# A mixture-of-experts tail in a hybrid decoder kernel: stored rows gathered during the last pair of blocks, the last pair's rows combined on chip

## The chip, the cores and the metric

The kernel runs as one program on one core of a Trainium2 chip. The metric is the device time of one execution in microseconds; of the kernel before there are three runs. The profile is of one further execution.

## The reference

One decoder layer over 512 tokens of width 1024, all in float32. First a mixer with two branches (an RWKV-7 recurrence and a Mamba-2 scan) with a residual; then a hierarchical mixture of experts with a residual; then a final RMSNorm. Only the part from the experts on is touched by the change:

```python
# h = RMSNorm(x), 512 tokens; 32 experts in 4 groups of 8
g_p, g_idx = top_k(softmax(h @ w_rg + b_rg), 1)          # one group
e_p, e_idx = top_k(softmax(logits of that group), 2)     # two experts in it
weights = g_p * e_p / sum(e_p)
hid = silu(xblk @ w_e1[e]) * (xblk @ w_e3[e])            # 1024 -> 512, per expert
y_expert = hid @ w_e2[e]                                  # 512 -> 1024
x = x + sum over the two chosen experts of weight * y_expert
out = RMSNorm(x) * final_g
```

Each token goes to two experts, so there are 1024 assignments. The reference pads the assignments of each expert to blocks; how they are blocked does not change the result.

## The kernel before

Each engine has its own program (SP, GpSimd, ScalarE, VectorE, TensorE), and they meet by semaphores. There is no planner: the order of the work is written out by hand. The mixer takes the first 1210 us or so. Then come the output product of the mixer, the router, and the experts.

**Router.** For each of four tiles of 128 tokens VectorE picks the group and the two experts (`select`, L1381 to L1405), TensorE adds up ranks (`ranks`), and VectorE turns these into the row of each assignment, `r_i` (L1432 to L1448). Rows are grouped in blocks of 64, one block for each of 32 experts and further blocks for experts with more than 64 rows. A table of the tokens in each block, `toks_i`, is a product of two one-hots: `oh_lo` (the row within its block) and `oh_hi` (the block, times the token's number), L1449 to L1458. A row without an assignment gets token 0. The weights of the two experts of a token, `sm[10]` and `sm[11]`, come a little later (L1472 to L1480). The normed rows lie in DRAM in `h2_d`.

**Experts.** Blocks are worked in pairs `i`, block `w = 2i + u`, in a loop whose end `last_pair` is read from `item_i`. SP loads w1, w3 and w2 of an expert (2 MB each) into slot `u` of `arena`, as soon as the products of block `w - 2` have been done with that slot (L439 to L443). GpSimd gathers the 64 rows of a block by an indirect DMA into `xs_sb[u]` (L567) and stores the block's result from `y_out[u]` to `ys_d` (L599). TensorE's order for block `w` is: transposes of the rows of block `w+1` (`rows_in_block`), wait for the gated hidden of `w`, its transposes, first products of `w+1` (`first_products`, w1 into the lower and w3 into the upper 64 partitions of two banks), second products of `w` (w2, in two halves of 512). ScalarE does silu of `w` (L864), the copy of the transposed rows of `w+1` (L858), the copy of the transposed hidden (L868) and the left half of y (L873). VectorE does the gate (L1491) and the right half of y (L1497).

**End.** VectorE waits until all stores and row gathers have landed and releases GpSimd (L1506), which gathers for each token tile and each of the two choices 128 rows of `ys_d` by `r_i` into `arena` (L614, eight gathers, the last four each behind an addition). VectorE adds each, times its weight, to `x1_tok` (L1513). Then the final norm of each tile: sum of squares on ScalarE (L883), root (L885), reciprocal and scaling on VectorE (L1520, L1521), and SP writes the tile out (L480). `ys_d` is zeroed early in the kernel by 25 transfers of 0.5 MB, five in each turn of five of the loop over the pairs of heads (L393).

Of the kernel before, what the change touches and what calls it, by code (L numbers as in the profile page):

```python
# [4 lines left out]
F32 = mybir.dt.float32  # L5
# [5 lines left out]
P = 128  # L11
D_MODEL = 1024
SEQ = 512
# [25 lines left out]
XS_ROWS = (MAX_BLOCKS + 2) * BLOCK  # L39
ZERO_PAIRS = 5  # L40
SLOTS = 52
ZERO_TILES = XS_ROWS // P // ZERO_PAIRS
# [6 lines left out]
def hybrid_block_kernel(nc, a, out):  # L49

    ctx = ExitStack()
    with ctx:
# [56 lines left out]
        ys_d = nc.dram_tensor("ys_d", [XS_ROWS, D_MODEL], F32, kind="Internal").ap()  # L109
        h2_d = nc.dram_tensor("h2_d", [SEQ, D_MODEL], F32, kind="Internal").ap()  # L110
# [3 lines left out]
        def w_cols(mat, kt0, col):  # L114
# [99 lines left out]
        sq_row = k6(D_MODEL)  # L214
        k8 = taker(ring_t)
# [7 lines left out]
        sm = [k8(TILES) for _ in range(12)]  # L223
# [7 lines left out]
        oh_lo = k8(2 * TILES * BLOCK).rearrange("p (n s) -> p n s", n=2 * TILES)  # L231
        oh_hi = k8(2 * TILES * SLOTS).rearrange("p (n w) -> p n w", n=2 * TILES)
# [8 lines left out]
        toks_i = ctx.enter_context(nc.sbuf_tensor("toks_i", [P, SLOTS], I32))  # L241
        cur_i = [ctx.enter_context(nc.sbuf_tensor(f"cur_i{u}", [P, 1], I32))[:, :] for u in range(2)]
# [3 lines left out]
        xs_sb = [k7(D_MODEL)[0:BLOCK] for _ in range(2)]  # L246
        xgT = k7(KT * BLOCK).rearrange("p (k s) -> p k s", k=KT)
        silu_hi = k7(EXPERT_FF)[BLOCK:2 * BLOCK]
        hid = k7(EXPERT_FF)[0:BLOCK]
        hidT = k7(FT * BLOCK).rearrange("p (k s) -> p k s", k=FT)  # L250
        y_out = [k7(D_MODEL)[0:BLOCK] for _ in range(2)]

        y_rows = [arena[:, n * D_MODEL:(n + 1) * D_MODEL] for n in range(2 * TILES)]

        (head_norm, head_act, k_ready, kb_rk, lorac_ready, dve_done_e, ginit_ready, x_in) = (
            sem(n) for n in "head_norm head_act k_ready kb_rk lorac_ready dve_done_e ginit_ready x_in".split())
        (rows_in, dtw_in, zeros_ready, ys_zeroed, idx_ready, masks_ready, sumsq_ready, ms_ready) = (
            sem(n) for n in "rows_in dtw_in zeros_ready ys_zeroed idx_ready masks_ready sumsq_ready ms_ready".split())
# [26 lines left out]
        (w3_in1, w2_in0, w2_in1, xb_in0, xb_in1, xg_tr, xg_ready, h13_mm) = (  # L285
            sem(n) for n in "w3_in1 w2_in0 w2_in1 xb_in0 xb_in1 xg_tr xg_ready h13_mm".split())
        (silu_ready, hid_ready, hid_tr, hidT_ready, y2_mm, ycopy_a, ycopy_b, yst0) = (
# [57 lines left out]
        def _(sp):  # L345
# [43 lines left out]
            with sp.Fori(1, 1 + ZERO_PAIRS) as c:  # L389
                load_pair(c)  # L390
                for n in range(ZERO_TILES):
                    row0 = (c - 1) * ZERO_TILES * P + n * P
                    sp.dma_start(ys_d[bass.ds(row0, P), :], zero_tile).then_inc(ys_zeroed, 16)  # L393
# [1627 lines left out]
```

## Time and profile before

| what | us |
|---|---|
| median of three runs | 1887.62 |
| lowest and highest | 1881.76, 1893.14 |
| the profiled execution's own time | 1886.27 |
| its span, first to last instruction | 1884.6 |
| busy in the span: TensorE, VectorE, ScalarE, GpSimd | 1642.9, 760.8, 398.1, 154.8 |

The mean granted clock of TensorE is 0.938 of full speed. Full speed is 2.4 GHz, and the other level that occurs, 0.50, is 1.2 GHz. The page's forty slices are 47 us each. The last twelve or so are the expert stage: there TensorE's busy share falls from 9 to 7 or 8 tenths, and the DMA engines' share rises to 9, with 375 to 409 GB/s; the last slice has 151 GB/s. TensorE is also called PE, VectorE DVE, ScalarE ACT and GpSimd POOL; PEld are TensorE's weight loads; a line number such as L1497 is the line of the kernel that issued the instruction, and many matmuls go through one helper, L1536. One float32 matmul shows as two records.

### The profile page before, as it was taken

The page shows a single profiled execution, that of the slowest core. Times are in us where ns is not written, and L with a number is a line of the kernel's source. Part 1 is how long each engine was busy: PE and PEld are TensorE (multiplying, and loading weights), DVE is VectorE, ACT ScalarE, POOL GpSimd, SP SyncE. Part 2 cuts the span into 40 slices and gives each one's busy share as a digit, 9 for nine tenths or more (in the row PEclk, how much of TensorE's full clock was granted, in tenths as well). Part 3 has the DMA queues.
Part 4 walks back from the last instruction along what each step waited for, and adds up shares of the span by engine and source line. Part 5 has one row for each costly group of instructions (what it writes and reads, how often), then busy time and mean ns, then how long its engine had stood idle before and what let it go on. Part 6 is the DMA issues. An engine that isn't in the chain of part 4 may idle for free.

```text
span 1884.6 us, 19120 instructions
## 1 busy us (share of the span) xinstructions
PE 1642.9 (87%) x6936; PEld 865.0 (46%) x6936; DVE 760.8 (40%) x1366; ACT 398.1 (21%) x595; POOL 154.8 (8%) x180
## 2 busy tenths in 40 slices
PE   6999999999998999999699999995788778887872
PEld 3477667766773544444344444453333333333330
DVE  4777787778664656564700000044101110111104
ACT  3323323332313242333200000011101110111101
POOL 0000000000000201010100000000001110111002
PEclk9999999999999999999899999997888998889986
DMA  4310221011103232222022222714999999999994
GB/s 130 111 68 23 89 89 67 22 33 34 34 23 101 72 96 85 71 89 73 17 78 78 78 78 73 265 62 176 375 394 403 407 393 393 397 409 399 399 365 151
DMA packets 143630, 315.53 MB, mean 167 GB/s; under 512 B 8930, under 2 KB 117708, under 8 KB 130796
## 3 DMA queue, kind: packets, MB, share of 16 engines
q1 hardware_dynamic: 136540, 291.41, 42.6%
q0 software_dynamic: 7008, 23.60, 3.6%
q8 instruction: 21, 0.34, 0.1%
q14 instruction: 13, 0.11, 0.0%
q10 hardware_dynamic: 48, 0.07, 0.0%
HBM read 289.30 MB, written 25.76 MB: 167 GB/s over the span
## 4 chain that ended last, share of the span: by engine, by line
PE 71%; DMA 17%; DVE 7%; issue 2%; ACT 2%; SPq 1%; POOL 0%; DVEq 0%; ACTq 0%; POOLq 0%
PE bank L1536 68%; DMA arena<-in_w_e 16%; PE bank L1639 1%; DVE ymT L1116 1%; PE bank L1602 1%; DVE arena L1056 1%; DVE arena L1320 1%; DVE arena L1231 0%; DVE arena L1257 0%; DVE arena L1254 0%; SPq L470 0%; DMA arena<-in_x 0%; PE bank L1783 0%; DVE arena L1299 0%; DVE ymT L1322 0%
## 5 line engine op out<-in xcount | busy, mean ns | idle before, releaser
L1536 PE MATMUL bank<-arena,ymT 128*64 128x512 f32 (+2 forms) x2816 | 551.3, 488 | 67.8 <-DMA arena<-in_w_e 58.2
L1536 PE MATMUL bank<-hT,ring 128*128 128x512 f32 x1312 | 591.1, 600 | 9.6 <-DVE arena L1231 7.5
L1536 PEld LDWEIGHTS bank<-arena,ymT 128*64 128x64 f32 (+1 forms) x2816 | 289.9, 170 | 314.7 <-issue 293.3
L1536 PEld LDWEIGHTS bank<-hT,ring 128*128 128x128 f32 x1312 | 243.7, 191 | 294.4 <-issue 290.3
L1536 PE MATMUL bank<-arena 128*64 128x128 f32 (+4 forms) x1144 | 202.3, 386 | 33.8 <-DVE arena L1265 12.3
L1497 DVE COPY ymT<-bank 64x512 f32<-64x512 f32 x32 | 22.2, 693 | 463.2 <-PE bank L1536 463.2
L1536 PEld LDWEIGHTS bank<-arena 128*64 128x64 f32 (+2 forms) x1144 | 124.8, 179 | 116.7 <-issue 54.8
L1536 PE MATMUL bank<-ymT,ring 128*128 128x512 f32 x256 | 111.2, 592 | 0.0
L873 ACT ACTIVATE ymT<-bank 64x512 f32<-64x512 f32 x32 | 18.9, 591 | 425.0 <-PE bank L1536 425.0
L1342 DVE TENSOR_TENSOR arena<-arena,bank 128x512 f32<-128x512 f32 x8 | 5.5, 689 | 252.0 <-PE bank L1536 252.0
L1536 PE MATMUL bank<-const,ymT 64*128 64x64 f32 x128 | 29.6, 314 | 56.4 <-DVE ymT L1491 49.5
L1536 PEld LDWEIGHTS bank<-ymT,ring 128*128 128x128 f32 x256 | 48.6, 190 | 61.2 <-issue 61.2
L1231 DVE SCALAR_TENSOR_TENSOR arena<-bank,const,arena 128x511 f32<-128x511 f32 (+2 forms) x72 | 52.8, 747 | 28.6 <-ACT arena L770 26.4
L1116 DVE TENSOR_TENSOR arena<-ymT,bank 128x512 f32<-128x512 f32 x64 | 44.0, 688 | 45.5 <-PE bank L1536 45.3
L1536 PEld LDWEIGHTS bank<-const,ymT 64*128 64x128 f32 x128 | 20.4, 199 | 87.0 <-DVE ymT L1491 54.5
L817 ACT ACTIVATE arena<-bank 128x512 f32<-128x512 f32 x16 | 9.6, 597 | 236.9 <-PE bank L1536 236.9
L599 POOL DMA_DIRECT2D ys_d<-ymT x32 | 18.2, 568 | 473.6 <-DVE ymT L1497 473.6
L1536 PE MATMUL bank<-ygT,ring 128*128 128x512 f32 x128 | 57.0, 598 | 0.0
L538 POOL TENSOR_TENSOR arena<-arena 128x1024 f32<-128x1024 f32 x12 | 28.0, 2346 | 307.8 <-ACT arena L778 214.5
L1070 DVE TENSOR_TENSOR ymT<-bank,const 128x512 f32<-128x512 f32 x64 | 39.7, 683 | 15.5 <-PE bank L1536 13.1
L504 POOL TENSOR_TENSOR arena<-arena 128x512 f32<-128x512 f32 x8 | 10.6, 1326 | 417.2 <-DVE arena L1021 417.2
L1491 DVE TENSOR_TENSOR ymT<-ymT,bank 64x512 f32<-64x512 f32 x32 | 33.0, 1030 | 27.9 <-ACT ymT L864 27.9
(301 smaller groups left out, 1393.6 us busy)
## 6 DMA issues: line engine op xcount, KB each, us to landing
arena<-in_w_e SPq DMA_DIRECT2D x96, 2048.0 KB, 15.1
ring<-in_w_in SPq DMA_DIRECT2D x82, 512.0 KB, 3.8
ys_d<-ygT SPq DMA_DIRECT2D x25, 512.0 KB, 6.3
arena<-acs_d SPq DMA_DIRECT2D x4, 2048.0 KB, 7.4
ring<-in_w_mamba_o SPq DMA_DIRECT2D x16, 512.0 KB, 3.7
ys_d<-ymT POOLq DMA_DIRECT2D x32, 256.0 KB, 8.0
ring<-in_w_rwkv_o SPq DMA_DIRECT2D x8, 512.0 KB, 3.7
arena<-in_w_out SPq DMA_DIRECT2D x2, 2048.0 KB, 11.1
```

Source lines behind the costliest of these rows:

```text
L538: nc.gpsimd.tensor_tensor(c_sb[j % 2], e_bc[:, :, j * P:(j + 1) * P], xbcT[:, 5, j * P:(j + 1) * P].unsqueeze(1).broadcast_to([P, 8, P]), ...
L873: nc.scalar.activation(y_out[u][:, 0:512], bk[4][0:BLOCK, :], ACT.Copy).then_inc(ycopy_a, 1)
L1056: link(V.tensor_tensor(y_3, y_3, bonus, ALU.add))
L1070: V.tensor_tensor(g_bk[:, :, j, h::2, :], bk[GRAM_BANKS[n % 4]].rearrange("p (o f t) -> p o f t", o=2, f=2), t4, ALU.mult).then_inc(gram_r ...
L1116: V.tensor_tensor([z1, z2, gi][r][:, half], gi[:, half], bk[[5, 3, 5][r] + q], ALU.add).then_inc(z_sum, 1)
L1231: ins = V.scalar_tensor_tensor(x, bk[t % 4][:, 0:SEQ - k], cprm[:, 5 * t + 3 - k:5 * t + 4 - k], x, ALU.mult, ALU.add)
L1320: link(V.reciprocal(rstd2, rstd2))
L1491: V.tensor_tensor(hid.rearrange("s (k q) -> s q k", k=FT), silu_hi.rearrange("s (q k) -> s q k", k=FT), bk[2 * u + 1][BLOCK:P, :].rearrang ...
L1497: V.tensor_copy(y_out[u][:, 512:1024], bk[5][BLOCK:P, :]).then_inc(ycopy_b, 1)
L1536: return T.matmul(dst, lhsT, rhs, start=start, stop=stop, skip_group_check=True)
L1602: last = T.transpose(bk[b][:, j * P:(j + 1) * P], src[:, j * P:(j + 1) * P], ident)
L1639: last = T.transpose(bk[3 + q][:, k * P:(k + 1) * P], gi[:, o:o + P], ident)
```

## The change

The stage works on pairs of 128 rows. One gather brings the rows of both blocks of a pair into `xs_sb`; the eight transposes are of 128x128, and one block's first products take half of their columns. The table of tokens is per pair, and unused rows now point at an added row of zeros, number 512 of `h2_d` (the token numbers are shifted by 512 in the product of the one-hots, and back). A second product of the one-hots gives the weight of each row (`slots`). Silu of block `w+1` on ScalarE and its gate on VectorE now stand ahead of the copies of y of block `w`.

The last pair is not stored. While its weights load and its products run, GpSimd waits for the stores of all pairs before it (and for the first products of block `2 last_pair`, since the gathered rows overwrite slot 0's w1 and w3), gathers the eight sets of stored rows, and VectorE adds them between the two copies of y of the last pair. The rows of the last pair are still zero in `ys_d` then, so such an assignment adds nothing. VectorE builds a one-hot `combine` of 128 rows by 512 tokens with the weight of each row in it, TensorE multiplies it with `y_pair` (eight products of 128x128 by 512, alternating two banks), and VectorE adds these to `x1_tok`, tile by tile, with the final norm.

```diff
-XS_ROWS = (MAX_BLOCKS + 2) * BLOCK
-ZERO_PAIRS = 5
-SLOTS = 52
+PAIR_ROWS = 2 * BLOCK
+MAX_PAIRS = MAX_BLOCKS // 2
+ZERO_PAIRS = 6
...
@@ gpsimd
+            pool.wait_ge(toks_ready, 2)
             pool.wait_ge(xg_tr, 1)
+            pick_rows(1)
+            pool.wait_ge(idx_ready, 3)
+            fetch_rows()
...
+            with pool.Fori(0, before_last) as i:
+                pool.wait_ge(xg_tr, i + 2)
+                pick_rows(i + 2)
+                pool.wait_ge(idx_ready, i + 4)
+                store_rows(i, 0)
+                fetch_rows()
+                store_rows(i, 1)
+            store_rows(before_last, 0)
+            store_rows(before_last, 1)
+            nc.gpsimd.tensor_copy(cur_f.unsqueeze(1), slots[:, bass.ds(last_pair, 1), :]).then_inc(picked, 1)
+            for u in range(2):
+                pool.wait_ge(YST[u], last_pair * 16)
+            pool.wait_ge(h13_mm, last_pair * 2 + 1)
...
             for t in range(TILES):
                 for k in range(2):
-                    if t >= 2:
-                        pool.wait_ge(ysum, 2 * (t - 2) + k + 1)
                     nc.gpsimd.indirect_dma_start(
                         out=y_rows[2 * t + k], out_offset=None, in_=ys_d,
...
@@ scalar
             def expert_pair(i, first, final):
                 for u in range(2):
                     w = i * 2 + u
-                    act.wait_ge(h13_mm, w + 1)
-                    nc.scalar.activation(silu_hi, bk[2 * u][0:BLOCK, :], ACT.Silu).then_inc(silu_ready, 1)
-                    if not (final and u == 1):
-                        copy_rows(w + 1)
                     act.wait_ge(hid_tr, w + 1)
...
+                    if u == 0 or not final:
+                        silu(w + 1, 1 - u)
...
+                    nc.scalar.activation(y_pair[u * BLOCK:(u + 1) * BLOCK, 0:512], bk[2][0:BLOCK, :], ACT.Copy).then_inc(ycopy_a, 1)
+                    if u == 0 and not final:
+                        copy_rows(i + 1)
...
@@ vector
+                lk(V.tensor_scalar(tok_id, tok_id, float(SEQ), None, ALU.subtract))
+                for b in range(TILES):
+                    lk(V.tensor_scalar(tok_row[:, b * P:(b + 1) * P], idx_i[:, 0:P], float(b * P), None, ALU.add))
...
+            lk(V.tensor_tensor(oh_val, oh_hi, tok_id.unsqueeze(2).broadcast_to([P, 2 * TILES, MAX_PAIRS]), ALU.mult))
+            V.tensor_tensor(oh_lo, idx_i[:, 0:PAIR_ROWS].unsqueeze(1).broadcast_to([P, 2 * TILES, PAIR_ROWS]),
+                            lo_i[:, :].unsqueeze(2).broadcast_to([P, 2 * TILES, PAIR_ROWS]), ALU.is_equal).then_inc(sel_ready, 1)
...
+            def expert_pair(i, first, final):
+                gated(i * 2 + 1, 1)
+                copy_y(i, 0, first)
+                if final:
+                    dve.wait_ge(picked, 1)
+                    V.tensor_scalar(combine, tok_row, cur_f[:, 0:1], cur_f[:, 1:2], ALU.is_equal, ALU.mult).then_inc(comb_ready, 1)
+                    for t in range(TILES):
+                        add_stored(t)
+                else:
+                    gated(i * 2 + 2, 0)
+                copy_y(i, 1, first)
...
+            def add_last(t):
+                for h in range(2):
+                    n = 2 * t + h
+                    x = x1_tok[:, t, h * 512:(h + 1) * 512]
+                    dve.wait_ge(comb_mm, n + 1)
+                    V.tensor_tensor(x, x, bk[COMB[n % 2]], ALU.add).then_inc(ysum, 1)
...
@@ tensor
             def expert_pair(i, first, final):
                 for u in range(2):
                     w = i * 2 + u
                     more = not (final and u == 1)
-                    next_seen = (i + 1 + u) * 16
-                    if more:
-                        rows_in_block(w + 1, 1 - u, next_seen)
                     pe.wait_ge(hid_ready, w + 1)
...
                     last.then_inc(y2_mm, 1)
+                    if u == 0 and not final:
+                        rows_in_pair(i + 1)
...
             expert_pair(last_pair, False, True)
+            pe.wait_ge(comb_ready, 1)
+            for n in range(2 * TILES):
+                if n == 0:
+                    pe.wait_ge(ycopy_a, last_pair * 2 + 2)
+                if n == 1:
+                    pe.wait_ge(ycopy_b, last_pair * 2 + 2)
+                if n >= 2:
+                    pe.wait_ge(ysum, n - 1)
+                mm(bk[COMB[n % 2]], combine[:, n // 2 * P:(n // 2 + 1) * P], y_pair[:, n % 2 * 512:(n % 2 + 1) * 512],
+                   True, True).then_inc(comb_mm, 1)
```

In the final norm the mean of squares and its 1e-6 move from VectorE into the root on ScalarE, as scale and bias. The squares are written to a scratch of their own. GpSimd's memset of the zero tile moves behind its two iotas.

## Rows read from the trace of the kernel before

**Rows 1.** Chain of waits in order of time, expert stage: start us, us, what.

```profile
1331.10 20.08 DMA arena<-in_w_e
1351.32 12.57 PE bank L1536 x48
...
1828.17 13.08 PE bank L1536 x48
```

**Rows 2.** Windows: stretch us, its length, busy us of each engine, PEclk, DMA share, GB/s.

```profile
1100.00:1150.00 50.00, 50.00 (x118) 22.15 (x117) 4.14 (x6) 1.19 (x2) 0.00 (x0) 1.00 0.28 77
1327.00:1329.00 2.00, 2.00 (x12) 0.57 (x8) 0.00 (x0) 0.00 (x0) 0.00 (x0) 1.00 0.58 246
1400.00:1500.00 100.00, 81.87 (x364) 33.23 (x364) 8.92 (x11) 11.18 (x21) 9.57 (x18) 0.86 1.01 402
1834.00:1836.00 2.00, 2.00 (x12) 0.71 (x10) 0.00 (x0) 0.00 (x0) 0.00 (x0) 1.00 0.00 0
...
1858.00:1866.00 8.00, 0.00 (x0) 0.00 (x0) 3.85 (x3) 1.15 (x2) 4.88 (x5) 0.50 0.91 313
```

**Rows 3.** DMA issues: destination<-source, queue, kind, count, KB each, median us to landing.

```profile
arena<-in_w_e SPq DMA_DIRECT2D x96, 2048.0 KB, 15.1
...
ys_d<-ymT POOLq DMA_DIRECT2D x32, 256.0 KB, 8.0
...
ymT<-h_d,cur_i POOLq DMA_INDIRECT x34, 11.4
```

**Rows 4.** Timeline of TensorE, two blocks: start us, us, what, idle before and releaser.

```profile
1760.22 12.91 PE L1536 MATMUL bank<-arena,ymT 128*64 128x512 f32 x48 [3.49 <-DMA arena<-in_w_e]
...
1777.10 10.52 PE L1536 MATMUL bank<-arena,ymT 128*64 128x512 f32 x48 [0.93 <-DMA arena<-in_w_e]
```

**Rows 5.** Timeline of all engines, from the last transposes to the first expert rows.

```profile
1277.90 0.60 PE L1893 MATMUL bank<-const,ygT 128*128 128x128 f32 x4
...
1297.29 0.59 DVE L1451 TENSOR_TENSOR ring<-idx_i,hi_i 128x416 f32<-128x416 int32 x1
...
1298.55 0.69 DVE L1454 TENSOR_TENSOR ring<-idx_i,lo_i 128x512 f32<-128x512 int32 x1
...
1302.26 0.95 POOL L567 DMA_INDIRECT ymT<-h_d,cur_i  x1 [8.70 <-DVE toks_i L1458]
...
1305.87 0.68 PE L1536 MATMUL bank<-const,ymT 64*128 64x64 f32 x2 [4.63 <-DMA ymT<-h_d,cur_i]
...
1307.34 0.60 ACT L858 ACTIVATE ymT<-bank 128x512 f32<-128x512 f32 x1 [2.40 <-PE bank L1952]
```

**Rows 6.** Timeline of all engines, the end of the kernel.

```profile
1823.17 0.57 POOL L599 DMA_DIRECT2D ys_d<-ymT  x1 [12.48 <-DVE ymT L1497]
...
1843.65 0.69 PE L1536 MATMUL bank<-const,ymT 64*128 64x64 f32 x2 [2.41 <-DVE ymT L1491]
...
1845.13 6.25 PE L1536 MATMUL bank<-arena,ymT 128*64 128x512 f32 x16 [0.47 <-ACT ymT L868]
...
1856.21 0.98 POOL L614 DMA_INDIRECT arena<-ys_d,r_i  x1 [2.74 <-DVE const L1506]
...
1860.45 1.28 DVE L1513 SCALAR_TENSOR_TENSOR ygT<-arena,ring,ygT 128x1024 f32<-128x1024 f32 x1 [4.51 <-DMA arena<-ys_d,r_i]
...
1862.83 2.61 DVE L1513 SCALAR_TENSOR_TENSOR ygT<-arena,ring,ygT 128x1024 f32<-128x1024 f32 x2 [1.10 <-DMA arena<-ys_d,r_i]
...
1866.04 1.28 DVE L1513 SCALAR_TENSOR_TENSOR ygT<-arena,ring,ygT 128x1024 f32<-128x1024 f32 x1 [0.61 <-DMA arena<-ys_d,r_i]
...
1869.12 0.16 DVE L1520 RECIPROCAL ring<-ring 128x1 f32<-128x1 f32 x1 [1.61 <-ACT ring L885]
...
1873.51 1.04 ACT L883 ACTIVATE hT<-ygT 128x1024 f32<-128x1024 f32 x1
...
1880.23 1.29 DVE L1521 SCALAR_TENSOR_TENSOR ygT<-ygT,ring,hT 128x1024 f32<-128x1024 f32 x1
```

**Rows 7.** The page's group of a 128x512 addition from PSUM.

```profile
L1342 DVE TENSOR_TENSOR arena<-arena,bank 128x512 f32<-128x512 f32 x8 | 5.5, 689 | 252.0 <-PE bank L1536 252.0
```

More of the change, by code:

```diff
@@ L222, in hybrid_block_kernel @@
         gs = [k8(TILES * 4).rearrange("p (t n) -> p t n", t=TILES) for _ in range(3)]
-        sm = [k8(TILES) for _ in range(12)]
+        sm = [k8(TILES) for _ in range(10)]
+        weights = k8(2 * TILES)
+        sm += [weights[:, 0:TILES], weights[:, TILES:2 * TILES]]
         thr = k8(32 * 8).rearrange("p (n b) -> p n b", n=32)
@@ L230, in hybrid_block_kernel @@
         tok_id = k8(2 * TILES)
[L231 to L232 removed]
+        oh_lo = k8(2 * TILES * PAIR_ROWS).rearrange("p (n s) -> p n s", n=2 * TILES)
+        oh_hi, oh_val = (k8(2 * TILES * MAX_PAIRS).rearrange("p (n w) -> p n w", n=2 * TILES) for _ in range(2))
+        slots = k8(2 * MAX_PAIRS).rearrange("p (w c) -> p w c", c=2)
+        cur_f = k8(2)
+        hid = k8(EXPERT_FF)[0:BLOCK]
+        hidT = k8(FT * BLOCK).rearrange("p (k s) -> p k s", k=FT)
         sq_sum = k8(2 * TILES)
@@ new lines, in _, with copy_y, add_stored @@
+            YST, YG = [yst0, yst1], [yg_in0, yg_in1, yg_in2, yg_in3]
+            def copy_y(i, u, first):
+                if not first:
+                    dve.wait_ge(YST[u], i * 16)
+                dve.wait_ge(y2_mm, i * 2 + u + 1)
+                V.tensor_copy(y_pair[u * BLOCK:(u + 1) * BLOCK, 512:1024], bk[2][BLOCK:P, :]).then_inc(ycopy_b, 1)
+            def add_stored(t):
+                dve.wait_ge(YG[t], 32)
+                for k in range(2):
+                    lk(V.scalar_tensor_tensor(x1_tok[:, t, :], y_rows[2 * t + k], sm[10 + k][:, t:t + 1], x1_tok[:, t, :],
+                                              ALU.mult, ALU.add))
@@ new lines, in _ @@
+            gated(0, 0)
+            dve.wait_ge(pos_mm, 3)
+            V.tensor_copy(slots[:, :, 1], bk[7][:, MAX_PAIRS:2 * MAX_PAIRS]).then_inc(toks_ready, 1)
+            expert_pair(0, True, False)
+            with dve.Fori(1, last_pair) as i:
+                expert_pair(i, False, False)
+            expert_pair(last_pair, False, True)
+            def add_last(t):
+                for h in range(2):
+                    n = 2 * t + h
+                    x = x1_tok[:, t, h * 512:(h + 1) * 512]
+                    dve.wait_ge(comb_mm, n + 1)
+                    V.tensor_tensor(x, x, bk[COMB[n % 2]], ALU.add).then_inc(ysum, 1)
@@ L1960, in first_products @@
                 for k in range(KT):
-                    mm(bk[2 * u][0:BLOCK, :], xgT[:, k, :], w1_sb[u][:, k, :], k == 0, k == KT - 1)
-                    last = mm(bk[2 * u + 1][BLOCK:P, :], xgT[:, k, :], w3_sb[u][:, k, :], k == 0, k == KT - 1)
-                last.then_inc(h13_mm, 1)
+                    if u == 0 and k % 4 == 0:
+                        pe.wait_ge(xg_ready, pair * 2 + 1 + k // 4)
+                    rows = xgT[:, k, u * BLOCK:(u + 1) * BLOCK]
+                    mm(bk[u][0:BLOCK, :], rows, w1_sb[u][:, k, :], k == 0, k == KT - 1)
+                    last = mm(bk[u][BLOCK:P, :], rows, w3_sb[u][:, k, :], k == 0, k == KT - 1)
+                    if k == KT - 1:
+                        last.then_inc(h13_mm, 1)
             def expert_pair(i, first, final):
```

205 lines of the change are left out of this document (89 added, 116 removed).

## The prediction

> **What bounds the kernel now.** I read the page first, then the chain of waits in order of time, then the windows over the expert stage, then the timelines of its two ends. All steps of the change but a few lie behind 1290 us, so the reader looks there. In the chain, from the end of the first block's second product on, the same pieces repeat: some 20 us from the issue of a weight load until w1 and w3 have landed, 12 to 13 us of products, the next issue [rows 1]. From 1351.32 to 1828.17 there are 28 blocks, 17.03 us each. In the chain 12 to 13 us of every 34 are TensorE's [rows 1], yet the DMA engines are the limit: over 1400 to 1500 us their busy share is 1.01 at 402 GB/s while TensorE has 81.87 of 100 us [rows 2]. A block needs 6.29 MB of weights and 0.52 MB of rows [rows 3], 6.8 MB / 402 GB/s = 16.9 us. That is the block time. TensorE waits in front of each block's products for w1 and w3 [rows 4], so work taken off its path inside the loop buys nothing.
>
> Two stretches are not so bound. At the entry the transfers are not yet continuous: at 1327 to 1329 us their share is 0.58, and the loads from w2 of block 2 on wait for the end of block 0 [rows 1, 2]. At the end the last weights are in by 1834 us (share 0.00 behind it) [rows 2], and what follows is a serial tail of 50 us: products of block 31 and 30, silu, gate, transposes, last product, copies, store, eight gathers, eight adds, norm, output [rows 6]. The change rebuilds this tail.
>
> **The loop.** With 96 loads there are 32 blocks, 16 pairs [rows 3]. The bytes per pair stay: one gather of 128 rows for two of 64. Silu of the next block moves ahead of the copy of y, so the 1.6 us in which TensorE waited for the gate disappear, but the landing of w1 and w3 comes no sooner: worth 0. What hides it is the transfer. Cover the other way: when w1 and w3 of a block land, 6.29 MB are still queued (w2 of it, w1 and w3 of the next), 15.7 us at 402 GB/s. The block's products take 10.52 us at full clock and 12.91 us where 3.49 us of idleness came before [rows 4]. I expect one unbroken wait per block now, so nearly each at 12.9 us; the queue still has 2.8 us left at the next issue. Worth 0. Gathers of pair i+2 are issued behind the store of its first half, a pair (34 us) ahead of need, against a median landing of 11.4 us [rows 3]: worth 0, even if it doubled. The single y_pair buffer waits for a store a whole pair old: 0.
>
> The gathers beyond the last block go. Before, between the end of block 0 and the arrival of the last w1 and w3, the blocks 3 to 32 are fetched, 30 of 0.262 MB; now pairs 2 to 15, as 28. 0.52 MB / 402 GB/s = 1.3 us off a saturated stretch.
>
> **The entry.** Costs on the path: the low one-hot doubles to 1024 elements. From 0.59 us for 416 and 0.69 us for 512 [rows 5] a further 512 cost 0.53 us. The high one-hot and its product shrink from 416 to 192 elements, 2 x 0.23 = 0.47 us less. The first gather has 128 rows: 64 rows took from 1302.26 to 1305.87, 3.6 us [rows 5], 128 rows took 4.2 us in the tail [rows 6], +0.6. Eight transposes of 128x128: four took 0.60 us at full clock, so eight, overlapping, about 1.0, and 1.8 at half clock, against 1.4 for the present ones (1305.87 to the copy at 1307.34) [rows 5], +0.4. Sum +1.0 us, between 0 and 2.5 (a gather no slower; or one twice as long less what overlaps). The sixteen products for the weights fall between the first products and the arrival of the first gate, where transposes of block 1 stood: 0. The extra vector operations on constants (1.3 us) lie beside the output products, where VectorE waits: 0, at most 1.3. The zeroing of 24 instead of 25 pieces lies in the first stage, which no weight load holds up: 0 (bounds -1 and +1, one 0.5 MB transfer).
>
> So w1 and w3 of block 31 land at 1828.2 + 1.0 - 1.3 = 1827.9; I count the tail from 1828.2 and take 0.3 us off at its end.
>
> **The tail, in times of the present trace.** The products of blocks 31 and 30 take the same 13.08 us, to 1841.2 [rows 1]. Silu and gate of block 31 now ran beside the last of them. The transposes follow at once, ScalarE copies y and then hidT (about 1 us in all, by its 0.60 us for 512 columns [rows 5]), and the last product starts at 1842.4 instead of 1845.13. The wait of 2.41 us for the gate [rows 6] goes, and about 1.1 us of idleness stay. Now it takes 6.25 us at half clock [rows 6]; at full clock that would be 3.4. End 1845.8, or 1848.7 if the clock has fallen.
>
> Meanwhile the stored rows. The store of block 29 is issued at 1823.17 [rows 6] and lands 8.0 us later under load [rows 3], at 1831.2. Then GpSimd starts eight gathers, 1.25 us apart (0.98 us each [rows 6] and a gap), from about 1831.8. In the trace of before the first landed 4.2 us after its issue and the fourth 9.8 us after the first's issue [rows 6], and the engines moved 313 GB/s [rows 2], 1.7 us per gather of 0.524 MB. So all eight need 9.8 + 4 x 1.7 = 16.6 us, plus 1.3 us for what is left of w2 of block 31: 1849.7. The pairs land at about 1839.5, 1843, 1846.3, 1849.7.
>
> VectorE does the copy of y(30) to 1841.9 and the one-hot (0.7 us each, by the 0.69 us row of 512 elements) [rows 7], and the eight adds of 1.305 us [rows 6]: 1842.6 to 1853.0. It wants the four pairs at 1842.6, 1845.2, 1847.8 and 1850.4, so each is just in time. Only behind them stands the copy of the second half of the last y: 1853.7. **VectorE is therefore the new last wait**: the last product ended 5 to 8 us earlier, and a half-clocked one costs nothing.
>
> Behind it: combine product 1 starts at 1853.7 after 6 us of idleness, at half clock. A product of 128x128 by 512 is two records of 0.424 us at full clock (118 records in 50 us) [rows 2], 1.7 us at half. Products 1 to 3 end at 1855.4, 1857.1, 1858.8, then 0.85 each, but from product 4 on VectorE holds them. VectorE's list is 8 adds of 0.69 [rows 7] and 4 norms of 1.5 us (0.16 us reciprocal, 1.29 us scaling) [rows 6], in the order add 0, 1, norm 0, add 2, norm 1, add 3, norm 2, norm 3. Walked through with the waits for products 1, 2 and 3: tiles 0 and 1 added at 1859.5, norm 0 to 1861.0 (its square takes 1.04 us, and VectorE waited 1.61 us for the root with its table load [rows 6]; together they are done by 1859.2), tile 2 added 1862.5, norm 1 to 1864.0, tile 3 to 1865.4, norm 2 to 1866.9, norm 3 to 1868.4. Before, the last norm ended at 1881.52 [rows 6] and the span at 1884.6, 3.1 us. New end: 1868.4 + 3.1 = 1871.5, less 0.3: **1871.2, a gain of 13.4 us**. The profiled execution took 1886.27, so 1872.9 on its terms; the median of the runs shown is 1.35 us above it, and I forecast 1874.
>
> Bounds of the tail: with the clock up throughout the combine 1.5 us better; down throughout 2 us worse; a gather twice as slow under the remaining load, 8 us worse. One rule to weigh against the rows: the Trainium skill ("DMA: Bandwidth & Descriptors", Anatomy of one DMA) puts a GpSimd DMA at 2.0 us plus its bytes over 436 GB/s. By it all eight gathers, as one, would take an estimated 11.6 us instead of 16.6 and never be late; the 313 GB/s of the trace's gathers disagree, and as VectorE is last either way the sum would be the same.
>
> **Rivals.** (a) The stored rows are late. For: the last pair has only 0.7 us to spare by my walk, and the gathers start while weights still arrive. Against: w2 is in by 1834. With an effective 5 us more, the last adds end at 1858: 1879. (b) The loop was bound by TensorE's chain after all; 1.6 us saved in each of 30 blocks, 48 us: 1826. For: in the chain every transfer of weights is followed by TensorE's products [rows 1]. Against: the share of 1.01. (c) Slower: the clock. The one long wait per block keeps TensorE at half clock for longer. It decides from where a block's products exceed 15.7 us, that is, from 10.4 us of a block at half clock; today it is about 5 us, twice 12.91 less 10.52 [rows 4]. Wholly at half clock a block takes 21 us instead of 17.03, over 29 blocks +115 us: 1989. For: today only waits like the 3.49 us one bring it down, and each block would have one. Against: it came back inside each such block. The Trainium skill ("TensorE: Matmul & The Clock Gate", HAM oscillation) describes just this, a wait for data in each step that makes each start cold; the trace agrees for single blocks, with a loss of 2.4 us which the transfers cover. (d) Entry and combine cost more than I give them, 6 to 13 us in all (first gather 2.5, clock 2, gathers 3, one-hots and reloads): 1882.
>
> **How the numbers follow.** Forecast, 1867 to 1879: 0.62. (a) 0.15, (b) 0.05, (c) 0.06, (d) 0.12. About 0.5%, 9.4 us, is what a measurement of this kernel can tell from no change. Faster by more than that, below 1878: the forecast's 0.57, (b), and 0.05 of (a), 0.67. Slower by more: (c) and 0.01 of (d), 0.07. The rest, 0.26, within. The range takes in the good ends of entry and tail (1865) and (a) and most of (d) (1884).
>
> **What would show it.** Right: block time still near 17.0 us with share 1.01; first product of block 31 within 1.5 us of 1828; the eight adds between 1842 and 1854 without waits above 1 us; combine products waiting for the copy of y; the last norm at 1868. Wrong: VectorE waiting for a gather behind 1846; a share under 0.97 in the loop; block products longer than 15 us.

## The result, and the profile after

| | kernel before | kernel after |
|---|---|---|
| median, us | 1885.93 (8 runs, 1881.01 to 1893.14) | 1873.86 (8 runs, 1869.17 to 1877.42) |
| profiled execution, own time | 1886.27 | 1874.6 |
| its span | 1884.6 | 1872.6 |

The ratio is 0.993, with a 95% interval of 0.9908 to 0.9952: faster by 12 us, where 1874 was forecast. The sum came out, but two of its terms did not. To see that, the span is cut at three events: the first load of expert weights into slot 1 (1278.09 before, 1279.49 after), the first load of the loop (w2 of block 2), and the start of block 31's products.

| stretch | before | after, forecast | after, measured |
|---|---|---|---|
| up to the first load | 1278.09 | 1278.1 | 1279.49 |
| entry, to w2 of block 2 | 51.38 | 52.4 | 58.55 |
| stream, to block 31's products | 498.7 | 497.4 | 492.46 |
| tail, to the end | 56.4 | 43.3 | 42.1 |

The first row is no part of the change (over all runs below it lies between 1272 and 1285), and so "span less first load" is not compared; the three lower rows are.

**Entry.** Timeline of the kernel after, all engines, with start us, us, what, idle before and releaser:

```profile
1299.48 1.23 DVE L1470 TENSOR_TENSOR ring<-idx_i,lo_i 128x1024 f32<-128x1024 int32 x1
...
1300.76 3.61 PE L1571 MATMUL bank<-ring 128*128 128x24 f32 x16 [6.51 <-DVE ring L1470]
...
1305.39 1.02 POOL L574 DMA_INDIRECT ymT<-h_d,cur_i  x1 [10.42 <-DVE toks_i L1475]
...
1310.28 0.80 PE L1571 MATMUL bank<-const,ymT 128*128 128x128 f32 x2 [5.92 <-DMA ymT<-h_d,cur_i]
...
1312.61 1.09 ACT L865 ACTIVATE ymT<-bank 128x512 f32<-128x512 f32 x2 [4.33 <-PE bank L1987]
...
1313.35 10.05 PE L1571 MATMUL bank<-arena,ymT 128*64 128x512 f32 x32 [0.78 <-ACT ymT L865]
...
1323.33 1.96 PE L1571 MATMUL bank<-ring 128*128 128x24 f32 x16
...
1325.78 8.78 PE L1571 MATMUL bank<-arena,ymT 128*64 128x512 f32 x32
...
1338.04 0.33 SPq L451 DMA_DIRECT2D arena<-in_w_e  x1
```

The kernel before had, for the product of the table:

```profile
1299.29 1.95 PE L1536 MATMUL bank<-ring 128*64 128x52 f32 x16 [6.45 <-DVE ring L1454]
```

The one-hot costs 1.23 us as forecast; what it feeds does not cost what was forecast. The sixteen records for the table take 3.61 us (1.95 before); gather and first transpose lie 4.9 us apart (3.6 in [rows 5]); the transposes need 2.33 us to the copy (1.47 in [rows 5]); and the weight products stand in TensorE's line, before the first transposes of the gated rows.

**Stream.** Windows of the kernel after (stretch, length, busy us of PE, PEld, DVE, ACT, POOL, granted clock, DMA share, GB/s):

```profile
1400.00:1800.00 400.00, 305.35 (x1370) 114.98 (x1368) 42.02 (x48) 49.33 (x96) 27.19 (x48) 0.86 0.98 403
1300.00:1305.00 5.00, 3.61 (x16) 3.49 (x16) 1.27 (x5) 0.00 (x0) 0.00 (x0) 0.50 0.00 0
1608.00:1610.00 2.00, 2.00 (x12) 0.49 (x8) 0.48 (x1) 0.00 (x0) 0.00 (x0) 1.00 0.92 393
1610.00:1612.00 2.00, 1.92 (x16) 1.50 (x14) 0.69 (x1) 1.18 (x3) 0.18 (x1) 1.00 0.62 139
1612.00:1614.00 2.00, 1.94 (x10) 0.77 (x12) 0.00 (x0) 0.78 (x3) 1.15 (x2) 1.00 0.88 360
1325.00:1330.00 5.00, 5.00 (x20) 1.99 (x21) 0.28 (x2) 0.39 (x1) 0.00 (x0) 0.66 0.88 364
```

The kernel before, over the same 400 us:

```profile
1400.00:1800.00 400.00, 316.60 (x1447) 129.58 (x1449) 39.92 (x47) 50.05 (x93) 39.89 (x72) 0.88 1.01 399
```

So it was 399 GB/s at a share of 1.01, and it is 403 GB/s at 0.98: less busy, more moved. And the queue runs dry for a moment nearly once per pair, as at 1610 us with 139 GB/s. Cut into windows of 2 us, eleven of the twelve pairs between 1400 and 1800 us have one with 131 to 262 GB/s; the kernel before has none under 272. The timeline of TensorE in the kernel after:

```profile
1596.76 10.00 PE L1571 MATMUL bank<-arena,ymT 128*64 128x512 f32 x32 [7.83 <-DMA arena<-in_w_e]
1606.58 3.61 PE L1571 MATMUL bank<-arena,ring 128*64 128x512 f32 x16
...
1612.06 7.09 PE L1571 MATMUL bank<-arena,ymT 128*64 128x512 f32 x32
1618.98 3.60 PE L1571 MATMUL bank<-arena,ring 128*64 128x512 f32 x16
...
1630.30 8.60 PE L1571 MATMUL bank<-arena,ymT 128*64 128x512 f32 x32 [7.16 <-DMA arena<-in_w_e]
```

The two blocks of a pair are no longer alike. One waits 7 to 8 us for weights and starts at half clock (10.00 us for 32 records); the other follows at once, at full clock (7.09). A pair takes 33.5 us here.

**Tail.** Timeline of the kernel after, all engines:

```profile
1825.52 0.53 POOL L600 DMA_DIRECT2D ys_d<-ymT  x1 [11.93 <-DVE ymT L1518]
...
1830.50 9.19 PE L1571 MATMUL bank<-arena,ymT 128*64 128x512 f32 x32 [5.96 <-DMA arena<-in_w_e]
...
1834.40 0.99 POOL L621 DMA_INDIRECT arena<-ys_d,r_i  x1 [0.53 <-issue]
...
1843.16 0.69 DVE L1518 COPY ymT<-bank 64x512 f32<-64x512 f32 x1 [1.75 <-PE bank L1571]
...
1843.89 0.55 DVE L1531 TENSOR_SCALAR ymT<-hT,ring 128x512 f32<-128x512 f32 x1
1844.15 3.65 PE L1571 MATMUL bank<-arena,ring 128*64 128x512 f32 x16 [0.47 <-ACT ring L878]
1844.35 10.53 DVE L1523 SCALAR_TENSOR_TENSOR ygT<-arena,ring,ygT 128x1024 f32<-128x1024 f32 x8
...
1854.91 0.69 DVE L1518 COPY ymT<-bank 64x512 f32<-64x512 f32 x1
...
1855.66 6.22 PE L1571 MATMUL bank<-ymT 128*128 128x512 f32 x10 [5.92 <-DVE ymT L1518]
1857.77 0.69 DVE L1551 TENSOR_TENSOR ygT<-ygT,bank 128x512 f32<-128x512 f32 x1 [1.45 <-PE bank L1571]
...
1868.29 1.29 DVE L1556 SCALAR_TENSOR_TENSOR ygT<-ygT,ring,hT 128x1024 f32<-128x1024 f32 x1
```

VectorE's eight additions are one row of 10.53 us with no idleness: no stored row is late. The last product has full clock and ends at 1847.8, yet the combine products start at 1855.66, released by VectorE's copy. That is the new last wait.

### The profile page after: what moved, and what is told of

Same layout as the page of the kernel before. It is cut to its first block, busy times and chain, and to the rows that moved or that the text cites. A ratio compares the mean times of both kernels' runs of the same rounds, so it can differ in the third digit from the quotient of the medians.

```text
span 1872.6 us, 18872 instructions
## 1 busy us (share of the span) xinstructions
PE 1638.8 (88%) x6824; PEld 853.2 (46%) x6824; DVE 768.8 (41%) x1379; ACT 395.5 (21%) x595; POOL 132.8 (7%) x144
## 3 DMA queue, kind: packets, MB, share of 16 engines
q1 hardware_dynamic: 136398, 290.89, 42.1%
## 4 chain that ended last, share of the span: by engine, by line
PE 72%; DMA 16%; DVE 8%; issue 2%; ACT 2%; SPq 1%; DVEq 0%; POOL 0%; ACTq 0%; POOLq 0%
PE bank L1571 69%; DMA arena<-in_w_e 15%; PE bank L1674 1%; DVE ymT L1129 1%; PE bank L1637 1%; DVE arena L1069 1%; DVE ygT L1523 1%; DVE arena L1333 1%; DVE arena L1244 0%; DVE arena L1270 0%; DVE arena L1267 0%; SPq L478 0%; DMA arena<-in_x 0%; PE bank L1818 0%; DVE arena L1312 0%
## 5 line engine op out<-in xcount | busy, mean ns | idle before, releaser
L1571 PE MATMUL bank<-arena,ymT 128*64 128x512 f32 (+2 forms) x2304 | 433.6, 457 | 127.9 <-DMA arena<-in_w_e 115.5
L1571 PEld LDWEIGHTS bank<-arena,ymT 128*128 128x128 f32 (+1 forms) x2304 | 241.1, 176 | 306.6 <-issue 279.5
L1509 DVE TENSOR_TENSOR ring<-ymT,bank 64x512 f32<-64x512 f32 x32 | 33.8, 1057 | 423.1 <-ACT ymT L870 423.1
L1571 PE MATMUL bank<-arena,ring 128*64 128x512 f32 x512 | 115.6, 592 | 0.5 <-ACT ring L878 0.5
L1571 PEld LDWEIGHTS bank<-arena,ring 128*64 128x64 f32 x512 | 38.5, 137 | 71.3 <-issue 70.7
L1571 PE MATMUL bank<-ymT 128*128 128x128 f32 (+1 forms) x272 | 41.9, 306 | 8.3 <-DVE ymT L1518 5.9
L1083 DVE TENSOR_TENSOR ymT<-bank,const 128x512 f32<-128x512 f32 x64 | 39.7, 684 | 15.5 <-PE bank L1571 13.2
L666 ACT ACTIVATE arena<-bank,const 128x512 f32<-128x512 f32 x24 | 16.5, 685 | 129.3 <-PE bank L1571 121.2
## 6 DMA issues: line engine op xcount, KB each, us to landing
arena<-in_w_out SPq DMA_DIRECT2D x2, 2048.0 KB, 11.2
```

Of the source, the lines that this page charges most:

```text
L1083: V.tensor_tensor(g_bk[:, :, j, h::2, :], bk[GRAM_BANKS[n % 4]].rearrange("p (o f t) -> p o f t", o=2, f=2), t4, ALU.mult).then_inc(gram_r ...
L1509: V.tensor_tensor(hid.rearrange("s (k q) -> s q k", k=FT), silu_hi.rearrange("s (q k) -> s q k", k=FT), bk[u][BLOCK:P, :].rearrange("s (q ...
L1571: return T.matmul(dst, lhsT, rhs, start=start, stop=stop, skip_group_check=True)
```

## The experiments

All cuts are those of the table above; each kernel was profiled once. Ratios are against runs of the kernel before on the same chip at the same time (medians from 1884.92 to 1888.77 us).

| kernel | median us | entry | stream | tail | GB/s, 1400 to 1800 |
|---|---|---|---|---|---|
| before | 1885.93 | 51.4 | 498.7 | 56.4 | 399 |
| after | 1873.86 | 58.6 | 492.5 | 42.1 | 403 |
| after, once more (one run) | 1871.27 | 55.5 | 496.0 | 42.2 | 400 |
| old tail | 1878.37 | 55.6 | 492.8 | 49.2 | 403 |
| old tail, stores from low partitions (one run) | 1879.25 | 58.5 | 491.9 | 49.9 | 403 |
| weight products later | 1868.17 | 55.1 | 492.2 | 42.4 | 404 |
| tail in eight banks | 1871.78 | 55.5 | 493.1 | 36.9 | 402 |
| both | 1862.62 | 55.3 | 493.4 | 37.1 | 404 |
| silu late | 1865.70 | 55.2 | 488.0 | 43.3 | 408 |
| unused rows spread | 1865.14 | 55.8 | 482.5 | 42.1 | 413 |
| two gathers of 64, three forms (one run each) | 1903 to 1910 | 55.7 to 58.2 | 528 to 531 | 42.1 to 42.4 | 373 |
| all that helped | 1853.98 | 55.8 | 480.2 | 37.7 | 414 |

**The old tail with the new loop.**

```diff
-            store_rows(before_last, 0)
-            store_rows(before_last, 1)
+            for i in (before_last, last_pair):
+                store_rows(i, 0)
+                store_rows(i, 1)
...
-                pool.wait_ge(YST[u], last_pair * 16)
+                pool.wait_ge(YST[u], last_pair * 16 + 16)
```

(and eight additions behind the stores in place of the combine)

> The changed kernel with the old end: the last pair is stored like the others, the eight gathers and additions follow it; pair gathers and the early silu stay, and the combine product is gone. My theory (the overlapped end gives the gain, the loop and the entry cost about what they save): the last product ends at about 1848 us as in the changed kernel, then store, gathers, additions and norm take the 33 us they took before (1851.4 to 1884.6), span about 1881, 1882 to 1883 by the clock, 8 to 10 us above the changed kernel. Rival (the pair gathers and the faster stream give most of the gain): the span is within 3 us of the changed kernel's 1872.6.

Ratio 0.9957 (0.9933 to 0.9982), tail 49.2 us. In its timeline:

```profile
1837.72 3.65 PE L1563 MATMUL bank<-arena,ring 128*64 128x512 f32 x16 [0.48 <-ACT ring L876]
...
1846.63 1.00 POOL L619 DMA_INDIRECT arena<-ys_d,r_i  x1 [0.54 <-issue]
...
1853.10 2.60 DVE L1542 SCALAR_TENSOR_TENSOR ygT<-arena,ring,ygT 128x1024 f32<-128x1024 f32 x2 [10.92 <-DMA arena<-ys_d,r_i]
```

So 7.2 of the tail's 14.3 us come without the overlap: the wait for the gate before the last product goes, and with it the half-clocked 6.25 us of [rows 6], now 3.65; all gathers are issued without waits for additions, and the norm keeps less on VectorE. The overlap of stored rows and last pair brings the other 7.1. That is less than the 8 to 10 us expected above, and the medians, taken on different chips, lie only 4.5 us apart. A second kernel of this form stored from the lower 64 partitions only, to ask whether the upper half's stores cost the stream:

```diff
-                    nc.scalar.activation(y_pair[u * BLOCK:(u + 1) * BLOCK, 0:512], bk[2][0:BLOCK, :], ACT.Copy)
+                    nc.scalar.activation(y_out[u][:, 0:512], bk[2][0:BLOCK, :], ACT.Copy)
```

> The kernel with the old end, and every block's result stored from the lower 64 partitions, as before the change. Theory B: the rate falls by 1 to 3 GB/s against the 403 of the same kernel with stores from both halves; theories A and C: no change.

1879.25 us, stream 491.9, 403 GB/s: they don't.

**The weight products behind the first pair.**

```diff
-            pe.wait_ge(sel_ready, TILES + 2)
-            for n in range(2 * TILES):
-                last = mm(bk[7][:, MAX_PAIRS:2 * MAX_PAIRS], oh_lo[:, n, :], oh_val[:, n, :], n == 0, n == 2 * TILES - 1)
-            last.then_inc(pos_mm, 1)
...
             expert_pair(0, True, False)
+            pe.wait_ge(sel_ready, TILES + 2)
+            for n in range(2 * TILES):
+                last = mm(bk[7][:, MAX_PAIRS:2 * MAX_PAIRS], oh_lo[:, n, :], oh_val[:, n, :], n == 0, n == 2 * TILES - 1)
+            last.then_inc(pos_mm, 1)
```

> The sixteen small products that give each row its weight move from before the first hidden transposes to behind the first pair. My theory (they cost the entry their 2 us and, as they are too small to hold the clock, another 1.7 us in the products behind them): the first w2 load of the loop is issued 3 to 4 us earlier against the first transposes of rows (27.8 us behind them in the changed kernel, now about 24), the 32 records behind them run in 7.1 us instead of 8.8, and the kernel gains 3 to 4 us. Rival (they only fill a wait for silu and gate, as I predicted): the load is issued within 1 us of where it was, no gain. A third way: the load comes earlier, but the end stays, since the transfers behind it are limited from the load before.

Ratio 0.9912 (0.9881 to 0.9943). Where the clock stays up, little is won: the entry is 55.1 against 55.5 in the repeat of the kernel after, since a wait for the gate fills the gap, and the first load of the loop comes 24.5 us behind the first transposes against 24.8 in that repeat:

```profile
1318.40 0.43 PE L1570 MATMUL bank<-const,ring 64*128 64x64 f32 x2 [1.74 <-DVE ring L1508]
```

"0 because between first products and gate" was thus wrong by 0.2 to 0.4 us only. The profile of the kernel after has a second loss there: 8.78 us for the 32 records at 1325.78 and a granted clock of 0.66 in 1325 to 1330. In the repeat the same records took 7.09 us, and the first 32 took 8.81 instead of 10.05:

```profile
1309.53 8.81 PE L1571 MATMUL bank<-arena,ymT 128*64 128x512 f32 x32 [0.78 <-ACT ymT L865]
...
1320.71 7.09 PE L1571 MATMUL bank<-arena,ymT 128*64 128x512 f32 x32
```

The entries of the profiles with one gather per pair fall into two groups, 55.1 to 55.8 and 58.5 to 58.6, with the kernel after in both: 2.9 of the 3.05 us between its two profiles lie in these two groups of 32 records. So 3 us of its entry are chance of the clock, and the weight products by themselves do not bring the loss. Whether the weight products make the slow case likelier is open: it was seen in two of seven profiles with them in their old place and in none of three with them moved, too few to tell. The 5.7 us between the medians is more than the profile accounts for, and I leave that open too.

**The last wait taken away.** ScalarE does both copies of the last pair's y, the combine uses eight banks, and one more tile is added before the first norm.

```diff
-        COMB = [3, 7]
+        COMB = [3, 7, 0, 1, 4, 5, 6, 2]
...
-                copy_y(i, 0, first)
+                if not final:
+                    copy_y(i, 0, first)
```

> At the end ScalarE makes both copies of y of the last pair, and the eight combine products go to eight banks and wait for no addition; of the norms one more addition pair goes ahead. My theory (VectorE is the last wait and the copy of y between its additions and the combine costs it its 0.7 us and 3.5 us of waits for products): the additions of stored rows start 1 to 2.5 us earlier, VectorE is never idle over 1 us between the first addition and the last norm but for the root's table load, and the last norm ends 4 to 5 us earlier against the start of the last block's first products (39.1 us behind it in the changed kernel, now about 34.5). Rival (the gathers set the end, VectorE only seemed last): VectorE starts earlier but waits for a gather, gain under 2 us.

Tail 36.9 us, 5.2 less; ratio 0.9913 (0.9879 to 0.9947). Timeline:

```profile
1839.35 2.60 DVE L1525 SCALAR_TENSOR_TENSOR ygT<-arena,ring,ygT 128x1024 f32<-128x1024 f32 x2 [0.91 <-DMA arena<-ys_d,r_i]
...
1842.11 5.25 DVE L1525 SCALAR_TENSOR_TENSOR ygT<-arena,ring,ygT 128x1024 f32<-128x1024 f32 x4 [0.15 <-DMA arena<-ys_d,r_i]
...
1843.33 7.11 PE L1575 MATMUL bank<-ymT 128*128 128x512 f32 x16 [0.84 <-ACT ymT L884]
...
1847.39 3.67 DVE L1554 TENSOR_TENSOR ygT<-ygT,bank 128x512 f32<-128x512 f32 x6
```

The products now run under the additions, at full clock; and the additions, begun 2.5 us sooner, meet the gathers. The three parts of this edit were not tried apart. The median shows less than the tail: 2.1 us under the kernel after, with runs from 1858.80 to 1875.20 us. Both edits together:

> The two edits together: weight products behind the first pair, and the end with ScalarE's copies and eight banks. If both theories hold the gains add, 7 to 9 us against the changed kernel, 1865 to 1867 by the median where the changed kernel has 1874; if the entry's edit is hidden by the transfers, about 4.5; if the gathers set the end, 3 to 4.

1862.62 us, ratio 0.9883 (0.9852 to 0.9914): 11.2 us under the kernel after, more than the 7 to 9 expected, and 5.5 under the kernel with the weight products moved alone. The tail of 37.1 us bears out the new end; the rest belongs to the open 5.7 us.

**Why the stream got faster.** My first theory was the form of the gather: one DMA of 128 rows instead of two of 64. The first two kernels go back to two, one into both halves of the tile, one into its lower half twice.

```diff
-                    out=xs_sb, out_offset=None, in_=h2_d,
-                    in_offset=bass.IndirectOffsetOnAxis(ap=cur_i, axis=0)).then_inc(rows_got, 16)
+                for b in range(2):
+                    nc.gpsimd.indirect_dma_start(
+                        out=xs_sb[b * BLOCK:(b + 1) * BLOCK], out_offset=None, in_=h2_d,
+                        in_offset=bass.IndirectOffsetOnAxis(ap=cur_i[0:BLOCK], axis=0)).then_inc(rows_got, 16)
```

> Each gather of 128 rows is made by two of 64 into the lower and the upper 64 partitions of the same buffer. The second uses the indices of the first, so the odd blocks work on the rows of the even ones: same bytes. Theory A (the number and form of the gathers sets the rate: 64-row gathers cost the engines more per byte): back to about 399 GB/s, share 1.00 or more, and the pair period from 33.9 to 34.1 us. Theory B (what counts is the partitions that the row traffic reads and writes: before, all of it used the lower 64): stays at 403, share 0.98. Theory C (neither; TensorE's reading or the order of issues): 403 too.

> As the split gather, but both gathers of 64 rows write the lower 64 partitions (the second into a buffer that nobody reads; blocks with odd number keep the rows of the first pair): same bytes. Theory A: about 399 as the split one. Theory B: 401 or less, below the split gather into both halves. Theory C: 403.

They took 1903.46 and 1906.63 us, over 30 us more than the repeat of the kernel after, and both streams fell to 373 GB/s, where every theory had 399 or more for the first of them. Both leave out the odd blocks' own rows, so their output is wrong. A third kernel took the right rows (`cur_i[0:BLOCK, b:b + 1]`). The second text below belongs to the repeat of the kernel after, which ran beside the first two:

> The changed kernel with each gather of 128 rows made by two of 64, now with the right indices for both (the table has a second column for the odd blocks), so no row is read twice. In the earlier split gather the second one read the rows of the first, and the stream fell to 373 GB/s. Theory A (gathers of 64 rows cost the engines more than their bytes, two in a row most): 373 to 380 GB/s again, last block's first products about 1855. Theory D (the rows read twice by neighbouring gathers did it): 399 to 403 GB/s, and as fast as the changed kernel within 5 us.

> The changed kernel once more, as the control of the stream for the three runs beside it. If the faster stream (403 against 399 GB/s over 1400 to 1800 us, share of the DMA engines 0.983 against 1.008) belongs to the kernel, it is seen again; if it was the luck of one execution, it lies near 399.

1909.57 us against 1871.27 (one run each, on two chips), and again 373 GB/s. Neither rows read twice nor partitions matter; two gathers back to back do. The repeat itself has 400 GB/s, so by the test set above some of the 4 GB/s is the luck of one execution; five other kernels with the same loop have 402 to 404, and the share of 0.98 came back each time.

```profile
1400.00:1800.00 400.00, 304.78 (x1344) 113.95 (x1345) 40.87 (x47) 48.70 (x95) 27.21 (x48) 0.85 0.98 400
```

The kernel with two right gathers, over the same stretch and in windows behind two gathers issued at 1592.45 and 1593.70:

```profile
1400.00:1800.00 400.00, 277.72 (x1262) 104.99 (x1259) 38.58 (x44) 45.14 (x88) 34.81 (x55) 0.84 0.98 373
...
1600.00:1602.00 2.00, 2.00 (x12) 0.59 (x8) 0.76 (x1) 0.00 (x0) 0.00 (x0) 1.00 1.08 311
1602.00:1604.00 2.00, 1.03 (x9) 0.49 (x5) 0.69 (x1) 0.97 (x2) 0.00 (x0) 1.00 1.09 295
1604.00:1606.00 2.00, 0.00 (x0) 0.00 (x0) 0.00 (x0) 0.00 (x0) 0.56 (x1) 1.00 0.84 225
1606.00:1608.00 2.00, 0.00 (x0) 0.00 (x0) 0.00 (x0) 0.00 (x0) 0.00 (x0) 0.86 1.09 317
```

The engines are busy nearly all the time and move 225 to 317 GB/s. The kernel before has such windows too:

```profile
1628.00:1630.00 2.00, 2.00 (x10) 0.72 (x8) 0.00 (x0) 0.00 (x0) 0.00 (x0) 0.87 1.12 315
1630.00:1632.00 2.00, 2.00 (x12) 0.77 (x10) 0.00 (x0) 0.00 (x0) 0.00 (x0) 1.00 1.06 305
```

What these gathers share is where they read. 1024 assignments fill 32 blocks of 64 rows, so half the rows are unused, and all of them point at one row of DRAM: token 0 before, row 512 after. The next kernel gives each lane a zero row of its own, with no byte less to gather:

```diff
-            sp.dma_start(h2_d[SEQ:SEQ + 1, :], zero_tile[0:1, :]).then_inc(zero_stored, 16)
+            sp.dma_start(h2_d[SEQ:SEQ + P, :], zero_tile).then_inc(zero_stored, 16)
...
+            lk(V.tensor_copy(cur_f[:, 0:1], idx_i[:, P:P + 1]))
+            lk(V.tensor_scalar(oh_val[:, 0, :], table, 0.0, cur_f[:, 0:1], ALU.is_equal, ALU.mult))
+            lk(V.scalar_tensor_tensor(oh_val[:, 0, :], table, float(SEQ), oh_val[:, 0, :], ALU.add, ALU.add))
```

> Half of the gathered rows are unused ones and all point at one row of zeros. Here they point at 128 rows of zeros, one for each place in the buffer (and the zeroing of that area grows from one row to 128; the table costs VectorE some 0.6 us more). Theory D' (many reads of one row hold the engines up): the rate rises by 1% or more, 4 GB/s, and the stream from the first w2 load of the loop to the last block's products shrinks from about 493 us to 488 or less. Rival (one row read many times costs as much as many rows): 492 to 496 us, no change but the 0.6.

Ratio 0.9861 (0.9813 to 0.9908), stream 482.5 us. In windows, over the same 400 us:

```profile
1400.00:1800.00 400.00, 311.52 (x1400) 117.50 (x1398) 42.01 (x48) 49.32 (x96) 27.17 (x48) 0.88 0.99 413
```

One row read by half of all lanes holds up the whole weight stream: 10 us of 493, or 13.5 against the repeat. The seven profiles of the loop that read one row, with one gather per pair and the early silu, lie between 491.9 and 496.0 us, so 482.5 is clear of them. The new zero rows also lie one behind the other in DRAM, lane by lane; rows that are spread otherwise were not tried.

**Silu and gate back behind the copies of y**, as before the change.

```diff
-                    if u == 0 or not final:
-                        silu(w + 1, 1 - u)
...
                     nc.scalar.activation(y_pair[u * BLOCK:(u + 1) * BLOCK, 0:512], bk[2][0:BLOCK, :], ACT.Copy).then_inc(ycopy_a, 1)
+                    if u == 0 or not final:
+                        silu(w + 1, 1 - u)
...
+                copy_y(i, 0, first)
                 gated(i * 2 + 1, 1)
-                copy_y(i, 0, first)
```

> The changed kernel with silu and gate of the next block put back behind the copies of y; all else stays. My prediction costed this move at nothing in the loop, since weights are late anyway: then the stream takes 492 to 496 us as in the changed kernel, and only the end is longer, by the 1.6 to 2.4 us before the last product that the additions of stored rows cover, so 0 to 1 us in all. Rival (the changed kernel's stream does run dry at each pair's boundary, 0.62 share and 139 GB/s at 1610 to 1612 us, because TensorE works its two blocks one behind the other; then a later gate moves the next loads): 1 to 2 us per pair, 15 to 30 us more.

Ratio 0.9874 (0.9832 to 0.9916), stream 488.0:

```profile
1400.00:1800.00 400.00, 307.65 (x1386) 116.01 (x1384) 41.35 (x48) 49.25 (x96) 27.19 (x48) 0.89 0.99 408
...
1604.00:1606.00 2.00, 0.83 (x7) 0.68 (x9) 1.03 (x1) 1.30 (x4) 0.78 (x3) 1.00 0.71 270
```

Both expectations missed, the rival by its sign: a later gate makes the stream faster. So the early silu, which I costed at 0, costs the stream 4.5 to 8 us. As the kernel before also had the late silu, I put the 10.7 us between 498.7 and 488.0 down to the gathers: 1.3 us by their bytes, the rest by one of 128 rows standing for two of 64. That is argued by what is left over, not shown: the order of TensorE's work and the size of its transposes differ too, these are single profiles, and the stream of one kernel varied by 3.5 us.

With silu late TensorE waits for weights 3 to 5.5 us in the first block of a pair, not 7 to 8. The lowest 2 us window of a pair has 238 GB/s in the median where the kernel after has 164, though single pairs still fall to 139. The loads of w2 follow each other, in turn, after 13.5 to 15.5 and 18.4 to 20.4 us; in the kernel after it is 12.4 to 13.5 and 19.7 to 21.8. So the later gate goes with a queue that is fed more evenly. No run changed the spacing by itself: that the order of silu and copy decides is shown, that it acts through the spacing is not.

**All that helped:** weight products later, eight banks, spread rows, silu late except in the last pair.

> All that paid, together: weight products behind the first pair, the end with ScalarE's copies and eight banks, unused rows spread over 128 rows of zeros, and silu and gate of the next block behind the copies of y in all pairs but the last. Measured alone against the changed kernel's stream of 492 to 496 us and end of 42.1 us (from the last block's first products): spread rows 482.5 us, late silu 488.0 us, the new end 37 us. If the causes are separate (reads of one row; the queue running dry at the pair's boundary), the stream takes 477 to 480 us, the end 37, and the median comes to 1846 to 1852. If both act through the same idle time of the queue, the stream stays at 482 us and the median at 1853 or above.

1853.98 us (5 runs, 1851.9 to 1855.9), ratio 0.9822 (0.9793 to 0.9852): 34 us under the 1887.97 of the kernel before on the same chip, and the fastest form found. The two gains in the stream don't quite add up: 10.0 and 4.5 would give 478, it has 480.2. The stream (477 to 480 expected) speaks for separate causes, the median (1853 or above) for a shared one, so that stays open. In its tail the next limit shows, the stored rows:

```profile
1824.90 2.60 DVE L1530 SCALAR_TENSOR_TENSOR ygT<-arena,ring,ygT 128x1024 f32<-128x1024 f32 x2 [1.58 <-DMA arena<-ys_d,r_i]
```

## Why the prediction was right and where it was wrong

- **Tail: right.** Counted from the start of block 31's products: last product at 13.7 us (forecast 14.2), additions 13.9 to 24.4 (14.4 to 24.8), second copy of y to 25.1 (25.5), last norm to 39.1 (40.2), span's end 42.1 (43.3). The last wait was the one named, and the eight-bank run took it away for 5.2 us. The last product had full clock; of my two values the lower held. The combine products began at half clock, as forecast: ten records took 6.22 us, where sixteen took 7.11 in the eight-bank run. The gathers started 3.9 us after block 31's products (3.6 forecast).
- **Entry: mis-sized,** +1.0 against +4.1 in the good phase of the clock and +7.2 in the profiled run. That is a step that failed: the sum counted VectorE's part of the table and left TensorE's at nothing. The terms of 4.1: the table's product +1.7, which I had left out of the sum; the 128-row gather +1.2 to 1.3 (+0.6 forecast); the transposes +0.9 (+0.4), at half clock; the weight products up to +0.4 (0). In 1300 to 1305 PEld is busy 3.49 of PE's 3.61 us at a clock of 0.50: with 128 columns of weights and 24 moving, loading the weights is the work. The Trainium skill ("TensorE: Matmul & The Clock Gate", LDWEIGHTS) puts the time of a weight load down to the number of its columns; the trace agrees, 1.95 us for sixteen records of 64 columns and 3.61 for sixteen of 128, both at a clock of 0.50, though the moving side shrank from 52 to 24 columns. With that term, my bound of 2.5 would have been about 4.
- **Loop "worth 0": wrong both ways.** "Now bound by the transfer" held: saving TensorE's gate wait bought nothing, and rival (b) is out. The step that failed is that a bound stream has one rate. I took 402 GB/s as given and asked only for bytes. Its rate depends on what the gathers read and how close they stand (373 to 414 GB/s at shares of 0.98 to 1.01), and the queue runs dry when the blocks pair up. I had counted 2.8 us of queue left at the next issue, for even blocks of 12.9 us. After one at 10.0 + 3.6 us the issue came 13.5 us behind the landing. By my count 2.2 us of queue should have been left; the rate fell to 139 GB/s as it came, so next to nothing was. The change gained 2.7 to 6.2 us here where I had 1.3. The early silu cost 4.5 to 8 of it, which is shown; so the rest of the change gained about 10.7, which I put down to one gather per pair in place of two.
- **Rivals.** (a) No addition waited for rows in the kernel after; when the additions began 2.5 us sooner they did, 0.9 us, and 1.6 in the kernel with all that helped. (c) One block of a pair starts at half clock, for 5 to 6 us, not most of it; 10.00 + 3.61 us stay under the 17 us of its transfer. (d) Came true in the entry only; the combine did not cost more.
- **Signs.** The additions without a wait and the combine held up by the copy of y were seen, and a pair of 33.5 us is 16.8 per block. The share was 0.98, where 1.01 was named. Block 31's products began at 1830.50, 2.5 us from the 1828 named where 1.5 was allowed; in the repeat it was 1827.29.

The total came so close by luck, because misses cancelled; the gain of the tail, 14.3 us where 13.1 was forecast, was no luck. Against the forecast, the profiled execution had +6.2 us in the entry and 1.4 ahead of it, −4.9 in the stream, −1.2 in the tail. In the repeat it was +3.1 in the entry and −2.3 ahead of it, −1.4 in the stream, −1.1 in the tail. Run to run the entry differs by 3 us and the stream by 3.5.

## What to carry to other kernels

A DMA share near 1 says that the engines are busy, not that they move all they can: compare GB/s between windows with and without gathers before calling a stretch bound, and don't let padding rows of a gather share one address. When work is moved early in a loop whose queue has under 3 us of slack, ask how evenly the issues will then fall. For products with few moving columns, count weight loads, at the clock that stands there. A tail that waits for one engine's list is shortened by giving an item of that list, on which the others wait, to an idle engine: here a copy of 0.69 us, with banks enough to run ahead, was worth 5 us of the tail.

## What was not expected of the hardware

- Gathers in which half the rows are one DRAM row slow the weight loads beside them: 403 against 413 GB/s with spread rows, as one gather of 128; 373 as two of 64 back to back; 399 as two of 64 a block apart. Why two are worse than one was not settled, nor whether two with spread rows would be.
- A 128-row gather with nothing else moving had landed 4.8 to 4.9 us after its issue (two profiles of the kernel after); a 64-row one, with a second issued 1.4 us behind it, after 3.6 (the kernel before).
- Two runs of one kernel differ by 1.2 us in the products of block 0 and by 1.7 in those of block 1, by when the granted clock rises and falls.
